# A gMLP layer's biases as 32-row products, and its spatial product cut in two halves around the next V product

## The chip, the cores and the metric

The kernel runs on all 8 cores of one Trainium2 chip. Each core computes its own share and no core waits for another. The metric is the device time of the slowest core, in microseconds (us). The batch of 8 prompts and the 128 sample sequences are split over the cores: one prompt of 2048 positions and 16 sample sequences of 4 positions for each, 2112 positions (columns) in all.

## The reference

Two layers are computed. Layer 0 is a causal convolution module and layer 1 a chunked gMLP (spatial gating); each is followed by a SwiGLU FFN with D = 1024 and D_FF = 2816. The change lies in the mixer of layer 1:

```python
def _sgu_mixer(h, w_in, b_in, ln_g, ln_b, w_s, b_s, w_out, b_out):
    z = jax.nn.gelu(h @ w_in + b_in, approximate=False)          # (B, L, 2*D_SGU)
    u, v = z[..., :D_SGU], z[..., D_SGU:]
    v = _layernorm(v, ln_g, ln_b)
    vc = v.reshape(B, n, c, SGU_HEADS, SGU_HEAD_DIM)             # chunks of c = 128 positions, 8 heads of 128
    w = w_s[:, :c, :c] * mask                                    # (H, c, c) causal position mixing
    mixed = jnp.einsum('hts,bnshd->bnthd', w, vc) + jnp.transpose(b_s[:, :c])[:, :, None]
    out = (u * mixed.reshape(B, L, D_SGU)) @ w_out + b_out
    return out, v
```

## The kernel before, in words

Activations lie with features on the partitions and positions along the columns. The columns are cut into tiles t = 0 to 3 of 512 prompt positions and tile 4 of 64 sample positions. The residual `XT` is fp32; `HT` holds the bf16 operand of the next product. All matmuls are bf16. Every engine has its program written out by hand (functions `tensor`, `scalar`, `vector`, `gpsimd`, `sync`), and waits are semaphore events named by keys such as ("vm", t, ii, hf).

PSUM has 8 banks, handed out strictly in turn by `banks.take`. A product that takes a bank first waits until the event that emptied it for its former owner ("free").

The gMLP stage goes through groups g = 0 to 3, one per prompt tile; the sample tile goes with group 3. In order on TensorE, per group:

- **V product** (`v_product`, L732): for each chunk ii of 128 positions and each half hf of the 1024 V features, 8 matmuls of 512 columns (L747, positions stationary, weights moving), and a ninth (L748) that adds the bias: a 128x128 tile of ones (`ONES2`) against `BR[:, 1]`, of whose 128 rows only the first two are not zero (the bias as a high and a low bf16 part). So 8 banks of 9 matmuls for a tile.
- **V norm**: ScalarE applies Gelu into `V` (L1040), VectorE takes layer norm statistics and subtracts the mean (`v_norm`, L1416 to L1420), ScalarE scales into bf16 `VB` (`v_scale`, L1050 to L1064).
- **O product** of the group before (`o_product`), which is added to `XT` by `add_out` (L1446); then `squares`, `norm_stat` (L465), `root` (L941, L945) and `norm` (L1226) make the FFN's input of that tile, "f1".
- **U product** (`u_product`), 8 banks of 8 matmuls, with Gelu into `U` (L1073).
- **Spatial product** (`s_product`, L760): for each chunk i and each half hh of the heads one bank, with 4 pairs of 128-column matmuls: `VB` against the masked weights `WM` (L773), and `BL` against `BR[:, 0]` (L777), both 128 rows of which five are not zero, for the layer norm's shift and the spatial bias. The sample tile uses 64 rows of `VB` and of `BDB` (L773) and 128 rows of `ONES2` and `BRS` (L775), 64 columns each.
- **Gating**: VectorE multiplies a bank by `U` into `HT` (`spatial`, L1436), which empties the bank.

Group 0 is special: its V product goes through the first half of the features for all chunks, then the second. It comes right behind the last FFN slice of layer 0, whose last tile's down products hold all 8 banks until VectorE has added them to `XT` (L1403), and behind the statistic of tile 2 for the gMLP norm, which takes the first of these banks. Behind it come the statistic of tile 3 and the U product of tile 0.

Weights are loaded by the POOL queue, one block of 1 MB per product half, into a ring of 5 blocks; a block's load is issued when the block five places before is marked done. The constant rows `BR`, `BL`, `BRS` are prepared during the FFN of layer 0 (`split_rows`, `split_sums`). The SP queue carries the small constant loads and then the sample's V output, which waits for "vn" (L1989).

Of the kernel before, what the change touches and what calls it, by code (L numbers as in the profile page):

```python
# [9 lines left out]
ALU = mybir.AluOpType  # L10
# [184 lines left out]
def build(known=None):  # L195
# [225 lines left out]
    def view_kn(i, cols=512):  # L421
        return ring(i)[:, 0:8 * cols].rearrange("p (k n) -> p k n", k=8)
# [4 lines left out]
    def block_ready(i):  # L427
        return "rbs%d" % (i % NRING), i


    def tensor(pe):
# [297 lines left out]
                norm_stat(after, order[-1])  # L729
            over(thirds, ("dm", l, LAST, order[-1], 7))  # L730

        def v_product(g, t):  # L732
            nb = 64 if t == 4 else 128
            pe.wait_ge(*n.at("ht", "sg", t, 7))
            blocks = range(1 if t == 4 else 4)
            for ii, hf in ([(ii, hf) for hf in range(2) for ii in blocks] if t == 0 else
                           [(ii, hf) for ii in blocks for hf in range(2)]):
                iv = BLOCK_AT[("v", g, hf)]
                if ii == 0:
                    pe.wait_ge(*n.at(*block_ready(iv)))  # L740
                b, before = banks.take(("vm", t, ii, hf))
                pe.wait_ge(*n.at("free", *before))
                if t == 0 and ii == 0 and hf == 0:
                    pe.wait_ge(*n.at("br"))
                wv = view_kn(iv)
                for k in range(8):
                    pe.matmul(PS[b][:nb, :], ht(t, k, None, ii * 128, nb), wv[:, k, :], start=(k == 0), stop=False)  # L747
                pe.matmul(PS[b][:nb, :], ONES2[:, :nb], BR[:, 1, hf * 512:(hf + 1) * 512], start=False,  # L748
                          stop=True).then_inc(*n.tick("vm", t, ii, hf))

        def u_product(g, group, half):
            iu = BLOCK_AT[("u", g, half)]
            pe.wait_ge(*n.at(*block_ready(iu)))
            wu = view_kn(iu)
            for c in range(4 * half, 4 * half + 4):
                for t in group:
                    product(("umm", t, c), [(wu[:, k, (c % 4) * 128:(c % 4) * 128 + 128], ht(t, k)) for k in range(8)], TILES[t][1])
            n.mark(("done", iu), ("umm", group[-1], 4 * half + 3))

        def s_product(t):  # L760
            nb = 64 if t == 4 else 128
            if t == 0:
                pe.wait_ge(*n.at("bl"))
            for i in range(1 if t == 4 else 4):
                vb = VB[4] if t == 4 else VB[i]
                pe.wait_ge(*n.at("vb", t, i))
                for hh in range(2):
                    b, before = banks.take(("sm", t, i, hh))
                    pe.wait_ge(*n.at("free", *before))
                    for hj in range(4):  # L770
                        h = hh * 4 + hj
                        o = PS[b][:, hj * 128:hj * 128 + nb]
                        pe.matmul(o, vb[:nb, h * 128:(h + 1) * 128], BDB[:, h, :] if t == 4 else WM[:, h, :], start=True, stop=False)  # L773
                        if t == 4:
                            ins = pe.matmul(o, ONES2[:, :], BRS[:, h, :], start=False, stop=True)  # L775
                        else:
                            ins = pe.matmul(o, BL[:, h * 128:(h + 1) * 128], BR[:, 0, h * 128:(h + 1) * 128], start=False, stop=True)  # L777
                    ins.then_inc(*n.tick("sm", t, i, hh))

        def o_product(g, group, half, between=None):  # L780
            io = BLOCK_AT[("o", g, half)]
# [102 lines left out]
        norm_stat("sg", 3)  # L884
        u_product(0, [0], 0)
        u_product(0, [0], 1)
        s_product(0)
        for g in (1, 2):
            v_product(g, g)
            for hf in range(2):  # L890
                n.mark(("done", BLOCK_AT[("v", g, hf)]), ("vm", g, 3, 1))
            o_product(g - 1, [g - 1], 0)
            o_product(g - 1, [g - 1], 1)
            u_product(g, [g], 0)
            u_product(g, [g], 1)
            s_product(g)
            norm_stat("f1", g - 1)
        v_product(3, 3)
        v_product(3, 4)
        for hf in range(2):  # L900
            n.mark(("done", BLOCK_AT[("v", 3, hf)]), ("vm", 4, 0, 1))
        o_product(2, [2], 0)
        u_product(3, [3, 4], 0)
        u_product(3, [3, 4], 1)
        s_product(3)
        s_product(4)
        o_product(2, [2], 1)
        o_product(3, [3, 4], 0)
        norm_stat("f1", 2)
# [11 lines left out]
    def scalar(act):  # L921
# [262 lines left out]
                    gate(0, s, j, t)  # L1184
        last_slice(0, "sg")

        for g in range(3):
            v_gelu(g)
            if g > 0:
                squares("f1", g - 1)  # L1190
            else:
                root("sg", 3)
            v_scale(g)
            u_gelu([g], 0)
            u_gelu([g], 1)
            if g > 0:
                root("f1", g - 1)
        v_gelu(3)
        v_scale(3)
        v_gelu(4)  # L1200
        u_gelu([3, 4], 0)
# [19 lines left out]
    def vector(dve):  # L1221
# [14 lines left out]
        def norm(site, t, cs=range(8)):  # L1236
            if 0 in cs:
                rstd(site, t)
            for c in cs:
                apply(site, t, c)  # L1240
# [163 lines left out]
                              op=ALU.add).then_inc(*n.tick("xd", l, s, t, m))  # L1404
            n.mark(("free", "dm", l, s, t, m), ("xd", l, s, t, m))

        def v_norm(t):
            nb = 64 if t == 4 else 128
            for ii in range(1 if t == 4 else 4):
# [18 lines left out]
        def spatial(t):  # L1428
            nb = 64 if t == 4 else 128
            for i in range(1 if t == 4 else 4):  # L1430
                for hh in range(2):
                    dve.wait_ge(*n.at("sm", t, i, hh))
                    if i == 0 and hh == 0:
                        dve.wait_ge(*n.at("ug", t, 7))
                        dve.wait_ge(*n.at("umm", t, 7))
                    dve.tensor_tensor(  # L1436
                        out=ht(t, hh * 4, hh * 4 + 4, i * 128, nb),
                        in0=PS[banks.of[("sm", t, i, hh)]][:].rearrange("p (j n) -> p j n", j=4)[:, :, :nb],
                        in1=(U4 if t == 4 else U)[:, hh * 4:hh * 4 + 4, i * 128:i * 128 + nb],
                        op=ALU.mult).then_inc(*n.tick("us", t, i, hh))  # L1440
                    n.mark(("free", "sm", t, i, hh), ("us", t, i, hh))

        def add_out(t, m):
            w = TILES[t][1]
# [239 lines left out]
        dve.wait_ge(*n.at("bcb"))  # L1684
        v_norm(0)
        norm("sg", 3)
        spatial(0)
        for t in (1, 2):
            v_norm(t)
            for m in range(8):  # L1690
                add_out(t - 1, m)
            pair_sum("f1", t - 1)
            spatial(t)
            norm("f1", t - 1)
        v_norm(3)
        for m in range(4):
            add_out(2, m)
        v_norm(4)
        spatial(3)
        spatial(4)  # L1700
        for m in range(4, 8):
            add_out(2, m)
        for m in range(4):
# [146 lines left out]
    def sync(sp):  # L1850
# [134 lines left out]
        for idx, row in enumerate((rows_d[2:3, :], rows_d[0:1, :], bs_d[0:1, :])):  # L1985
            if idx > 0:
                sp.wait_ge(*n.at("b", 3, idx - 1))
            sp.dma_start(out=FS, in_=row.broadcast_to([5, D])).then_inc(*n.tickd("fsd", idx))
        sp.wait_ge(*n.at("vn"))  # L1989
        sp.dma_start(out=nv_o[:, :], in_=V[0][:64, :]).then_inc(*n.tickd("nvo"))  # L1990

# [113 lines left out]
```

## Time and profile before

| | us |
|---|---|
| median of 3 runs | 1462.16 (1461.49 to 1485.18) |
| the profiled execution | 1462.97 |
| its span, first to last instruction, slowest core | 1461.9 |
| spans of the 8 cores | 1456.6 to 1461.9 |
| TensorE busy in the span | 1409.3 (96%) |
| VectorE busy | 730.3 (50%) |
| ScalarE busy | 453.0 (31%) |

The mean granted TensorE clock is 0.989 to 0.991 on all cores. A matmul's shown duration includes the time in the pipeline, so matmuls overlap in the trace; what one costs in a stream is the distance from start to start. The gMLP stage runs from about 766 to 968 us of the span. In a timeline each line is the start, the duration, the engine, the kernel line, the operation with output and inputs, the shapes and the count, and in brackets the idle time before it and who ended it.

### The profile page before, as it was taken

To read this page: it belongs to the slowest core of one execution; us is meant where nothing else is said; L and a number is where in the kernel's file an instruction comes from. 1 tells how busy PE (TensorE), PEld (TensorE's weight loads), DVE (VectorE), ACT (ScalarE), POOL (GpSimd) and SP (SyncE) were. 2 spreads that over 40 slices of the span, in tenths; PEclk is the share of its full clock that TensorE was granted. 3 is DMA by queue.
4 is the path that set the end of the run, shared out by engine and by line. 5 is a ranking of instruction groups with operands and counts; after the bars stand their busy time and mean duration, and the time that the engine had idled before them with its cause. 6 is when DMAs were issued, how large, how long until landed. Compare 5 with 4: busy or idle time off the path is not lost.

```text
span 1461.9 us, 23406 instructions; the slowest of 8 cores (1456.6 to 1461.9 us)
## 1 busy us (share of the span) xinstructions
PE 1409.3 (96%) x8504; PEld 697.0 (48%) x8504; DVE 730.3 (50%) x1169; ACT 453.0 (31%) x679; POOL 49.0 (3%) x105
## 2 busy tenths in 40 slices
PE   5899969999999999999999999999999999999996
PEld 2366554344444444445444455544444444444554
DVE  3654368655526463144477565443624313425358
ACT  4644365641110101100446346542010111010254
POOL 0110000000000000000000000000000000000000
PEclk9999979999999999999999999999999999999998
DMA  9685799133204030213027577840313013111005
GB/s 216 129 179 160 197 244 194 24 59 59 76 1 87 2 58 15 55 33 59 1 58 137 97 126 132 151 88 0 65 24 58 15 18 70 26 33 30 1 32 207
DMA packets 58844, 117.53 MB, mean 80 GB/s; under 512 B 4479, under 2 KB 42879, under 8 KB 51022
## 3 DMA queue, kind: packets, MB, share of 16 engines
q0 software_dynamic: 12672, 67.77, 26.4%
q1 hardware_dynamic: 46062, 48.27, 11.1%
q8 instruction: 72, 1.18, 0.3%
q14 instruction: 38, 0.31, 0.1%
HBM read 161.05 MB, written 24.44 MB: 127 GB/s over the span
## 4 chain that ended last, share of the span: by engine, by line
PE 89%; DVE 4%; DMA 3%; issue 2%; ACT 2%; SPq 0%; DVEq 0%; ACTq 0%; POOLq 0%
PE ps L437 70%; PE ps L514 6%; PE ps L747 4%; PE ps L549 2%; PE ps L465 1%; DMA XT<-xt 1%; PE ps L628 1%; DMA GA<-gsc 1%; PE ps L612 1%; DVE HT L1226 1%; PE ps L449 1%; DVE CH L1341 1%; DVE YF L1734 1%; PE ps L485 1%; PE ps L773 1%
## 5 line engine op out<-in xcount | busy, mean ns | idle before, releaser
L437 PE MATMUL ps<-HT,RB 128*128 128x512 bf16 (+1 forms) x3392 | 728.8, 375 | 0.0
L437 PEld LDWEIGHTS ps<-HT,RB 128*128 128x128 bf16 x3392 | 328.4, 98 | 377.6 <-issue 0.7
L437 PE MATMUL ps<-HID,RB 128*128 128x512 bf16 (+1 forms) x1440 | 306.8, 375 | 0.3 <-DVE HID L1392 0.3
L1403 DVE TENSOR_TENSOR XT<-ps,XT 128x512 f32<-128x512 f32 (+1 forms) x328 | 218.7, 678 | 77.2 <-PE ps L437 76.4
L437 PEld LDWEIGHTS ps<-HID,RB 128*128 128x128 bf16 x1440 | 140.3, 98 | 161.8 <-issue 0.6
L1392 DVE TENSOR_TENSOR HID<-ps,SGB 128x512 bf16<-128x512 f32 (+2 forms) x114 | 64.7, 581 | 227.7 <-PE ps L437 210.1
L1392 DVE TENSOR_TENSOR HID<-ps,SG 128x512 bf16<-128x512 f32 (+1 forms) x110 | 64.0, 595 | 204.2 <-PE ps L437 172.8
L1028 ACT ACTIVATE SGB<-ps 128x512 f32<-128x512 f32 (+2 forms) x114 | 57.6, 509 | 341.0 <-PE ps L437 340.1
L1028 ACT ACTIVATE SG<-ps 128x512 f32<-128x512 f32 (+1 forms) x110 | 57.2, 521 | 336.6 <-PE ps L437 335.2
L933 ACT ACTIVATE HT<-XT 128x1024 bf16<-128x1024 f32 (+2 forms) x64 | 80.3, 1267 | 101.8 <-PE ps L437 41.4
L1226 DVE SCALAR_TENSOR_TENSOR HT<-XT,VEC,RSTD 128x512 bf16<-128x512 f32 x112 | 75.8, 747 | 44.5 <-ACT RSTD L945 44.5
L514 PE MATMUL ps<-HT,RA 128*128 128x512 bf16 x416 | 91.1, 379 | 0.0
L514 PEld LDWEIGHTS ps<-HT,RA 128*128 128x128 bf16 x416 | 40.3, 98 | 48.2
L747 PE MATMUL ps<-RB,HT 128*128 128x512 bf16 x256 | 60.5, 379 | 0.3 <-DVE HT L1436 0.3
L1256 DVE SCALAR_TENSOR_TENSOR GST<-ps,VEC,SIG 128x512 bf16<-128x512 f32 x32 | 24.0, 751 | 62.0 <-ACT SIG L952 62.0
L628 PE MATMUL ps<-HT,RP 128*128 128x512 bf16 x192 | 45.0, 391 | 3.7 <-ACT RSTD L941 1.3
L549 PE MATMUL ps<-GA,WTB 128*128 128x256 bf16 x320 | 45.1, 278 | 3.2 <-DMA GA<-gsc 2.2
L465 PE MATMUL ps<-HT,ONESM 128*128 128x512 bf16 (+1 forms) x132 | 33.2, 380 | 14.7 <-ACT HT L933 14.6
L952 ACT ACTIVATE SIG<-ps,VEC 128x512 f32<-128x512 f32 (+1 forms) x40 | 23.6, 610 | 66.0 <-PE ps L514 61.0
L747 PEld LDWEIGHTS ps<-RB,HT 128*128 128x128 bf16 x256 | 24.8, 98 | 30.7 <-issue 1.4
L1436 DVE TENSOR_TENSOR HT<-ps,U 128x512 bf16<-128x512 f32 x32 | 19.5, 683 | 31.2 <-ACT U L1073 20.9
L1446 DVE SCALAR_TENSOR_TENSOR XT<-ps,VEC,XT 128x512 f32<-128x512 f32 x32 | 23.6, 750 | 21.0 <-PE ps L437 20.9
(172 smaller groups left out, 918.2 us busy)
## 6 DMA issues: line engine op xcount, KB each, us to landing
RB<-w_in POOLq DMA_DIRECT2D x16, 1024.0 KB, 12.9
RB<-w_gate POOLq DMA_DIRECT2D x10, 1024.0 KB, 12.2
RB<-w_up POOLq DMA_DIRECT2D x10, 1024.0 KB, 12.8
RB<-w_down POOLq DMA_DIRECT2D x10, 1024.0 KB, 9.2
RB<-w_out POOLq DMA_DIRECT2D x8, 1024.0 KB, 15.1
csc<-STG SPq DMA_DIRECT2D x12, 544.0 KB, 9.4
y_p<-YF SPq DMA_DIRECT2D x6, 1024.0 KB, 4.4
CH<-csc SPq DMA_DIRECT2D x8, 576.0 KB, 7.0
```

Source lines behind the costliest of these rows:

```text
L437: ins = pe.matmul(PS[b][:, :cols], w, x, start=(i == 0), stop=(i == len(pairs) - 1))
L465: ins = pe.matmul(PS[b][:, :w], ONESM[:], ht(t, c), start=(c == 0), stop=(c == last))
L514: ins = pe.matmul(PS[b][:, :w], RA[W_SLOT[c]][:, i, k, :], x, start=(k == 0), stop=(k == 7))
L549: pe.matmul(o, wt[:, g % 2, s, :], ga[:, g, 4 - s:4 - s + UP].rearrange("p (a u) -> p a u", a=2), start=(s == 0), stop=(s == NSH - 1))
L628: ins = pe.matmul(PS[b][:, :w], RP[m // 2][:, k, (m % 2) * 128:(m % 2) * 128 + 128], ht(t, k), start=(k == 0), stop=(k == 7))
L747: pe.matmul(PS[b][:nb, :], ht(t, k, None, ii * 128, nb), wv[:, k, :], start=(k == 0), stop=False)
L933: act.activation(out=ht(t, c0, c1), in_=xtile(t, c0, c1), func=AF.Square).then_inc(*n.tick("sqa", site, t, c0))
L1028: act.activation(out=sg[:, :w], in_=PS[banks.of[("gm", l, s, j, t)]][:, :w], func=AF.Silu) \
L1226: dve.scalar_tensor_tensor(out=ht(t, c), in0=xtile(t, c), scalar=vcol(GAIN[site], c), in1=rstd_of(site, t), op0=ALU.mult, op1=ALU.mult).th ...
L1256: ins = dve.scalar_tensor_tensor(out=g[:, :, 64 * t:64 * t + 64], in0=a1[:].rearrange("p (q u) -> p q u", q=NPH), scalar=vcol(V_B1A, c), i ...
L1392: dve.tensor_tensor(out=HID[l][:, j, t0:t0 + w], in0=PS[banks.of[("um", l, s, j, t)]][:, :w], in1=sg[:, :w], op=ALU.mult).then_inc(*n.tick ...
L1403: dve.tensor_tensor(out=xtile(t, m), in0=PS[banks.of[("dm", l, s, t, m)]][:, :w], in1=xtile(t, m), op=ALU.add).then_inc(*n.tick("xd", l, s ...
```

## The change

Six parts, all in the gMLP stage of layer 1:

1. The rows of `BL` and `BR` are copied three times, to partitions 32, 64 and 96, by six small DMAs on the SP queue (event "rows4").
2. `v_product` works in batches of four banks: it waits for all four, issues four bias products of 32 rows and 512 columns, one in each group of 32 rows and each into its own bank, and then the four times 8 matmuls. The sample's batch has two banks.
3. `s_product` works in halves of four heads: one bank now holds one head's four chunks (512 columns). Again four banks are waited for, four bias products of 32 rows and 512 columns come first, then 16 matmuls of 128 columns. `spatial` goes by heads.
4. The spatial product's two halves alternate with the two batches of the next group's V product. `norm_stat("f1", g - 1)` comes behind the second batch.
5. The sample's spatial product uses 64 rows on both sides.
6. ScalarE and VectorE get a new order: `v_scale` before the squares, U's Gelu before the next V's Gelu, the root behind that; `v_norm` is split in two halves of two chunks, each behind half of `spatial`; `norm("f1", g - 1)` comes behind the second.

```diff
-        def v_product(g, t):
+        def v_product(g, t, parts=(0, 4)):
             nb = 64 if t == 4 else 128
-            pe.wait_ge(*n.at("ht", "sg", t, 7))
...
-                for k in range(8):
-                    pe.matmul(PS[b][:nb, :], ht(t, k, None, ii * 128, nb), wv[:, k, :], start=(k == 0), stop=False)
-                pe.matmul(PS[b][:nb, :], ONES2[:, :nb], BR[:, 1, hf * 512:(hf + 1) * 512], start=False,
-                          stop=True).then_inc(*n.tick("vm", t, ii, hf))
+            if t == 0:
+                pe.wait_ge(*n.at("rows4"))
+            for first in parts[:1 if t == 4 else 2]:
+                batch = order[first:first + 4]
+                places = [banks.take(("vm", t, ii, hf)) for ii, hf in batch]
+                for b, before in places:
+                    pe.wait_ge(*n.at("free", *before))
+                for r, ((ii, hf), (b, _)) in enumerate(zip(batch, places)):
+                    pe.matmul(PS[b][:nb, :], ONES2[32 * r:32 * r + 32, :nb], BR[32 * r:32 * r + 32, 1, hf * 512:(hf + 1) * 512],
+                              start=True, stop=False)
+                if first == 0:
+                    pe.wait_ge(*n.at("ht", "sg", t, 7))
+                for (ii, hf), (b, _) in zip(batch, places):
...
+                    for k in range(8):
+                        ins = pe.matmul(PS[b][:nb, :], ht(t, k, None, ii * 128, nb), wv[:, k, :], start=False, stop=(k == 7))
+                    ins.then_inc(*n.tick("vm", t, ii, hf))
-        def s_product(t):
...
+        def s_product(t, hh):
+            if hh == 0:
+                for i in range(4):
+                    pe.wait_ge(*n.at("vb", t, i))
+            heads = range(4 * hh, 4 * hh + 4)
+            places = [banks.take(("sm", t, h)) for h in heads]
+            for b, before in places:
+                pe.wait_ge(*n.at("free", *before))
+            for r, (h, (b, _)) in enumerate(zip(heads, places)):
+                pe.matmul(PS[b][:, :].rearrange("p (i n) -> p i n", i=4), BL[32 * r:32 * r + 32, h * 128:(h + 1) * 128],
+                          BR[32 * r:32 * r + 32, 0, h * 128:(h + 1) * 128].unsqueeze(1).broadcast_to([32, 4, 128]),
+                          start=True, stop=False)
+            for h, (b, _) in zip(heads, places):
+                for i in range(4):
+                    ins = pe.matmul(PS[b][:, i * 128:i * 128 + 128], VB[i][:, h * 128:(h + 1) * 128], WM[:, h, :],
+                                    start=False, stop=(i == 3))
+                ins.then_inc(*n.tick("sm", t, h))
...
+        def s_sample():
...
+                    pe.matmul(o, VB[4][:64, h * 128:(h + 1) * 128], BDB[:, h, :], start=True, stop=False)
+                    ins = pe.matmul(o, ONES2[:64, :], BRS[:64, h, :], start=False, stop=True)
...
+        for g in range(3):
+            if g > 0:
+                o_product(g - 1, [g - 1], 0)
+                o_product(g - 1, [g - 1], 1)
+                u_product(g, [g], 0)
+                u_product(g, [g], 1)
+            s_product(g, 0)
+            v_product(g + 1, g + 1, (0,))
+            s_product(g, 1)
+            v_product(g + 1, g + 1, (4,))
+            if g > 0:
+                norm_stat("f1", g - 1)
...
+        v_gelu(0)
+        root("sg", 3)
         for g in range(3):
-            v_gelu(g)
+            v_scale(g)
             if g > 0:
                 squares("f1", g - 1)
-            else:
-                root("sg", 3)
-            v_scale(g)
             u_gelu([g], 0)
             u_gelu([g], 1)
+            v_gelu(g + 1)
             if g > 0:
                 root("f1", g - 1)
-        v_gelu(3)
...
+        for g in range(3):
+            if g > 0:
+                for m in range(8):
+                    add_out(g - 1, m)
+                pair_sum("f1", g - 1)
+            spatial(g, range(4))
+            v_norm(g + 1, range(2))
+            spatial(g, range(4, 8))
+            v_norm(g + 1, range(2, 4))
+            if g > 0:
+                norm("f1", g - 1)
...
+        sp.wait_ge(*n.at("b", 4, 0))
+        sp.wait_ge(*n.at("bl"))
+        for r in range(1, 4):
+            sp.dma_start(out=BL[32 * r:32 * r + 5, :], in_=BL[0:5, :]).then_inc(*n.tickd("rows4", r, 0))
+            sp.dma_start(out=BR[32 * r:32 * r + 5, :, :], in_=BR[0:5, :, :]).then_inc(*n.tickd("rows4", r, 1))
+        n.mark(("rows4",), ("rows4", 3, 1))
         sp.wait_ge(*n.at("vn"))
```

Group 3 has no V product to alternate with: after V(3) comes the sample's V product, O(2) first half, U(3) with U of the sample, then both halves of the spatial product in a row, then the sample's.

## Rows read from the trace of the kernel before

**Rows 1.** The page: busy time per engine, and the chain that ended last.
```profile
PE 1409.3 (96%) x8504; PEld 697.0 (48%) x8504; DVE 730.3 (50%) x1169; ACT 453.0 (31%) x679; POOL 49.0 (3%) x105
PE 89%; DVE 4%; DMA 3%; issue 2%; ACT 2%; SPq 0%; DVEq 0%; ACTq 0%; POOLq 0%
```

**Rows 2.** TensorE's waits from 764 to 975 us: who, for whom, total, times, longest.
```profile
PE ps L747 <- DVE HT L1436: 0.3, 1, 0.3
```

**Rows 3.** Groups by form, 764 to 975 us: line, operation, shapes, count, busy, mean ns.
```profile
L777 PE MATMUL ps<-BR,BL 128*128 128x128 bf16 x128 | 15.2, 219 | 0.0
...
L748 PE MATMUL ps<-BR,ONES 128*128 128x512 bf16 x32 | 12.1, 379 | 0.0
```

**Rows 4.** Timeline, group 0: V product, statistic, U, spatial, V of tile 1.
```profile
764.73 4.87 DVE L1403 TENSOR_TENSOR XT<-ps,XT 128x512 f32<-128x512 f32 x8
...
766.30 1.89 PE L747 MATMUL ps<-RB,HT 128*128 128x512 bf16 x8
...
781.84 1.89 PE L465 MATMUL ps<-HT,ONESM 128*128 128x512 bf16 x8
...
796.24 4.73 ACT L1073 ACTIVATE U<-ps,VEC 128x512 f32<-128x512 f32 x8
797.38 0.22 PE L773 MATMUL ps<-WM,VB 128*128 128x128 bf16 x1
797.44 0.22 PE L777 MATMUL ps<-BR,BL 128*128 128x128 bf16 x1
...
801.15 4.88 DVE L1436 TENSOR_TENSOR HT<-ps,U 128x512 bf16<-128x512 f32 x8 [4.63 <-PE ps L777]
...
801.98 1.89 PE L747 MATMUL ps<-RB,HT 128*128 128x512 bf16 x8 [0.26 <-DVE HT L1436]
...
817.52 27.79 PE L437 MATMUL ps<-HT,RB 128*128 128x512 bf16 x128
```

**Rows 5.** Timeline, VectorE and ScalarE behind the V product of tile 0 and tile 1.
```profile
779.54 1.28 DVE L1416 BATCH_NORM_STATS2 STAT<-V 128x6 f32<-128x512 f32 x2
...
782.43 1.28 DVE L1416 BATCH_NORM_STATS2 STAT<-V 128x6 f32<-128x512 f32 x2
...
817.78 0.60 ACT L1040 ACTIVATE V<-ps 128x512 f32<-128x512 f32 x1 [1.29 <-PE ps L748]
```

**Rows 6.** Timeline, group 2: first matmul of the spatial product, and ScalarE before it.
```profile
878.94 3.71 ACT L933 ACTIVATE HT<-XT 128x2048 bf16<-128x2048 f32 x2 [13.22 <-PE ps L437]
...
890.34 4.73 ACT L1073 ACTIVATE U<-ps,VEC 128x512 f32<-128x512 f32 x8
892.49 0.22 PE L773 MATMUL ps<-WM,VB 128*128 128x128 bf16 x1
```

**Rows 7.** Timeline, the sample's V product (stationary tile of 64 columns) and the U product behind it.
```profile
912.30 1.91 PE L747 MATMUL ps<-RB,HTS 128*64 128x512 bf16 x8
...
916.31 8.81 PE L437 MATMUL ps<-HT,RB 128*128 128x512 bf16 x40
...
924.95 0.40 PE L437 MATMUL ps<-HTS,RB 128*128 128x64 bf16 x8
```

**Rows 8.** Timeline, end of the spatial product of tile 3, and the sample's, 64 and 128 rows in turn.
```profile
937.78 3.24 ACT L1073 ACTIVATE U<-ps,VEC 128x512 f32<-128x512 f32 x8
...
942.42 0.22 PE L777 MATMUL ps<-BR,BL 128*128 128x128 bf16 x1
942.58 0.20 PE L773 MATMUL ps<-BDB,VB 64*128 64x64 bf16 x1
942.71 0.20 PE L775 MATMUL ps<-BRS,ONES 128*128 128x64 bf16 x1
...
944.62 5.56 PE L437 MATMUL ps<-HT,RB 128*128 128x512 bf16 x25
```

**Rows 9.** Last write of `BR`; the SP queue's longest wait.
```profile
L1605 DVE CAST BR<-ps x2: 679/679/679, 567.1 to 569.8; 1x512 bf16<-1x512 f32 x2
...
SPq L1989 <- DVE V L1425: 441.8, 1, 441.8
```

More of the change, by code:

```diff
@@ L730, in last_slice @@
             over(thirds, ("dm", l, LAST, order[-1], 7))
-        def v_product(g, t):
+        def v_product(g, t, parts=(0, 4)):
             nb = 64 if t == 4 else 128
-            pe.wait_ge(*n.at("ht", "sg", t, 7))
             blocks = range(1 if t == 4 else 4)
[L736 to L745, printed above, removed]
-                for k in range(8):
-                    pe.matmul(PS[b][:nb, :], ht(t, k, None, ii * 128, nb), wv[:, k, :], start=(k == 0), stop=False)
-                pe.matmul(PS[b][:nb, :], ONES2[:, :nb], BR[:, 1, hf * 512:(hf + 1) * 512], start=False,
-                          stop=True).then_inc(*n.tick("vm", t, ii, hf))
+            order = [(ii, hf) for hf in range(2) for ii in blocks] if t == 0 else [(ii, hf) for ii in blocks for hf in range(2)]
+            if t == 0:
[11 more added lines that the diff above has]
+                for (ii, hf), (b, _) in zip(batch, places):
+                    iv = BLOCK_AT[("v", g, hf)]
+                    if ii == 0:
+                        pe.wait_ge(*n.at(*block_ready(iv)))
+                    wv = view_kn(iv)
+                    for k in range(8):
+                        ins = pe.matmul(PS[b][:nb, :], ht(t, k, None, ii * 128, nb), wv[:, k, :], start=False, stop=(k == 7))
+                    ins.then_inc(*n.tick("vm", t, ii, hf))
@@ L758, in u_product @@
             n.mark(("done", iu), ("umm", group[-1], 4 * half + 3))
-        def s_product(t):
[L761 to L775, printed above, removed]
-                        else:
-                            ins = pe.matmul(o, BL[:, h * 128:(h + 1) * 128], BR[:, 0, h * 128:(h + 1) * 128], start=False, stop=True)
-                    ins.then_inc(*n.tick("sm", t, i, hh))
+        def s_product(t, hh):
[15 more added lines that the diff above has]
+                ins.then_inc(*n.tick("sm", t, h))
+            if hh == 1:
+                n.mark(("sm", t, 3, 1), ("sm", t, 7))
@@ new lines, in s_sample @@
+        def s_sample():
+            pe.wait_ge(*n.at("vb", 4, 0))
+            for hh in range(2):
+                b, before = banks.take(("sm", 4, 0, hh))
+                pe.wait_ge(*n.at("free", *before))
+                for hj in range(4):
+                    h = hh * 4 + hj
+                    o = PS[b][:, hj * 128:hj * 128 + 64]
+                    pe.matmul(o, VB[4][:64, h * 128:(h + 1) * 128], BDB[:, h, :], start=True, stop=False)
+                    ins = pe.matmul(o, ONES2[:64, :], BRS[:64, h, :], start=False, stop=True)
+                ins.then_inc(*n.tick("sm", 4, 0, hh))
@@ L886, in tensor @@
         u_product(0, [0], 1)
[L887 to L898, printed above, removed]
+        for g in range(3):
[10 more added lines that the diff above has]
+                norm_stat("f1", g - 1)
+            if g < 2:
+                for hf in range(2):
+                    n.mark(("done", BLOCK_AT[("v", g + 1, hf)]), ("vm", g + 1, 3, 1))
         v_product(3, 4)
@@ L904, in tensor @@
         u_product(3, [3, 4], 1)
-        s_product(3)
-        s_product(4)
+        s_product(3, 0)
+        s_product(3, 1)
+        s_sample()
         o_product(2, [2], 1)
@@ L1185, in scalar @@
         last_slice(0, "sg")
+        v_gelu(0)
+        root("sg", 3)
         for g in range(3):
-            v_gelu(g)
+            v_scale(g)
             if g > 0:
                 squares("f1", g - 1)
-            else:
-                root("sg", 3)
-            v_scale(g)
             u_gelu([g], 0)
             u_gelu([g], 1)
+            v_gelu(g + 1)
             if g > 0:
                 root("f1", g - 1)
-        v_gelu(3)
         v_scale(3)
@@ L1405, in add_down, with v_norm @@
             n.mark(("free", "dm", l, s, t, m), ("xd", l, s, t, m))
-        def v_norm(t):
+        def v_norm(t, blocks=range(4)):
             nb = 64 if t == 4 else 128
-            for ii in range(1 if t == 4 else 4):
+            for ii in [0] if t == 4 else blocks:
                 i = 4 if t == 4 else ii
@@ L1426, in v_norm, with spatial, spatial_sample @@
                                          op0=ALU.mult, op1=ALU.add).then_inc(*n.tick("vn"))
[L1428 to L1441, printed above, removed]
+        def spatial(t, heads):
+            for h in heads:
+                dve.wait_ge(*n.at("sm", t, h))
+                if h == 0:
+                    dve.wait_ge(*n.at("ug", t, 7))
+                    dve.wait_ge(*n.at("umm", t, 7))
+                dve.tensor_tensor(out=ht(t, h), in0=PS[banks.of[("sm", t, h)]][:], in1=U[:, h, :],
+                                  op=ALU.mult).then_inc(*n.tick("us", t, h))
+                n.mark(("free", "sm", t, h), ("us", t, h))
+            if 7 in heads:
+                n.mark(("us", t, 3, 1), ("us", t, 7))
+        def spatial_sample():
+            for hh in range(2):
+                dve.wait_ge(*n.at("sm", 4, 0, hh))
+                if hh == 0:
+                    dve.wait_ge(*n.at("ug", 4, 7))
+                    dve.wait_ge(*n.at("umm", 4, 7))
+                dve.tensor_tensor(
+                    out=ht(4, hh * 4, hh * 4 + 4), in0=PS[banks.of[("sm", 4, 0, hh)]][:].rearrange("p (j n) -> p j n", j=4)[:, :, :64],
+                    in1=U4[:, hh * 4:hh * 4 + 4, :], op=ALU.mult).then_inc(*n.tick("us", 4, 0, hh))
+                n.mark(("free", "sm", 4, 0, hh), ("us", 4, 0, hh))
         def add_out(t, m):
@@ L1686, in vector @@
         norm("sg", 3)
[L1687 to L1695, printed above, removed]
+        for g in range(3):
[9 more added lines that the diff above has]
+                norm("f1", g - 1)
         for m in range(4):
@@ L1698, in vector @@
         v_norm(4)
-        spatial(3)
-        spatial(4)
+        spatial(3, range(8))
+        spatial_sample()
         for m in range(4, 8):
```

## The prediction, as it was put on record

> **What bounds the kernel.** I read the page first: TensorE is busy for 96% of the span and makes up 89% of the chain that ended last, while VectorE has 50% and ScalarE 31% [rows 1]. So a change pays where it takes time from TensorE, or a wait. Then TensorE's waits in the gMLP stage: one of 0.3 us [rows 2]. The groups by form give what is to be removed: 128 spatial bias matmuls and 32 for V of the prompt tiles (two more for the sample) [rows 3]. Their mean durations include the pipeline, so I price by distances in the timeline. 72 matmuls of V(0) take 781.84 - 766.30 = 15.54 us, 0.216 each; a block's eight without the bias take 1.73 [rows 4]. A 128-column matmul costs 0.0555 (797.38 to 797.44, rounded [rows 4]; 64 of them fill 3.55 us). In a stream, 64 columns cost 0.03 ((0.40 - 0.19) / 7) [rows 7].
>
> **The new bias batch.** Four matmuls of 32 rows and 512 columns in four row groups do not occur in the trace. The nearest rows are the sample's spatial products, where 64 and 128 rows alternate: start to start is 0.13 us for 64 columns [rows 8] against 0.03 in a stream [rows 7]. The step from the last 128-column matmul to the first 64-row one is 0.16, also 0.10 over its 0.055 [rows 8]. So a change of row layout costs 0.104, and a batch has two, into 32 rows and back. TensorEngine Tiling in the Trainium skill (Tiling Modes, Key Properties) says that changing the tiling mode drains the engine; by that rule, the trace agrees, at 0.104 each, and without such a drain the sum below would be about -8.4 instead.
>
> For the four products I take one stream of 512 columns, 0.216, plus three steps of 0.03 for the later three: 0.305. With two switches the batch costs 0.51 us. Bounds: 0.22, when neither switches nor steps cost; and 0.21 + 4 x 0.216 = 1.07, when the four run one behind the other. I take 0.51, since the switch is measured here and the four write to four banks. The Trainium skill, TensorE: Matmul & The Clock Gate (Part 3), gives 3.07x for four such products. As an estimate from that page they would take 4 x 0.216 / 3.07 = 0.28, the batch 0.49 and the sum -4.8; no row here shows four row groups.
>
> **V batch**: four bias matmuls (0.86) go, 0.51 comes: -0.35, and the batch is 0.51 + 32 x 0.216 = 7.42. **Half a spatial product**: 16 bias matmuls (0.89) go, 0.51 comes: -0.38, and the half is 1.40.
>
> **Group 0.** The V batch now waits for four banks at once. They come from the additions that start at 764.73, 0.61 apart, 0.68 long [rows 4]; the norm statistic has the first bank, so the batch needs the fifth addition: 764.73 + 4 x 0.61 + 0.68 = 767.85. From VectorE's end to TensorE's start is 0.15 (801.15 + 0.68 to 801.98 [rows 4]). Biases start at 768.0 where the product started at 766.30: a new wait of 1.7 us. V(0) ends at 768.0 + 2 x 7.42 = 782.84, not 781.84; statistic and U product move by 1.0, so U ends at 798.4. V's chain on VectorE starts at 779.54 and takes 2.89 per chunk [rows 5], bound by itself, so U's Gelus stay at 796.24 to 800.97 [rows 4]. The first half of the spatial product needs four of them: 798.76, and ends at 800.16. V(1)'s first batch needs all eight: 800.97 + 0.15 = 801.12, again a wait, of 1.0. Then 7.42, 1.40 and 7.42 end at 817.36. Before it was 817.52 [rows 4]: **-0.16**. The gain of this group (some 3 us) goes into two waits.
>
> **Groups 1 and 2.** There before was no wait, so the whole saving counts if the new orders hold: 2 x 0.35 + 2 x 0.38 = 1.46 each, **-2.92**. What must hold, with X as the end of the U product:
> - A bank is free 0.26 (end of a V block at 817.52 to its Gelu at 817.78) + 0.60 + 0.15 = 1.01 behind its product's end [rows 4, 5]. V batches need it 1.40 behind (the half spatial product is between): margin 0.4. This takes Gelus that keep up. Before they did not: in group 2 they end at 890.34 + 4.73 = 895.07, 2.6 us behind 892.49 [rows 6], since `v_scale` and two table loads came between squares and Gelu. They now come ahead of the squares, hidden under the O product.
> - `v_norm` of two chunks now stands ahead of the second four heads. Chunk 1 is ready at X + 1.40 + 7.42 + 0.86 = X + 9.7 and takes at most 2.89, four heads 2.4: X + 15. The O product asks at 2 x 8.82 + 0.43 = X + 18.07. Margin 3 us. Moved squares, root and norm feed only the FFN.
>
> The moved statistic costs what it did. Its bank comes from the fifth head, X + 13.2, asked for at X + 17.6. Weight blocks are marked done by the same matmul as before.
>
> **The sample's V**: two bias matmuls (0.43) become 0.21 + 0.25 = 0.46; the step between 128- and 64-column stationary tiles (912.30 to 916.31 holds 18 matmuls of 3.89 and 0.1 [rows 7]) stays once into, once out of. I take **-0.1**.
>
> **Group 3.** Both halves in a row. The second needs the last four of the Gelus that start at 937.78 and take 3.24 [rows 8]: 941.02 + 0.15 + 1.40 = 942.57, where it ended at 942.42 + 0.06 = 942.48: **+0.1**. ScalarE, not TensorE, sets this one.
>
> **The sample's spatial product**: from 942.48 to 944.62 for 16 matmuls [rows 8]. With 64 rows on both sides: two switches and 16 x 0.03 = 0.69. **-1.45**. Nearly a third of the gain, from the smallest edit.
>
> **Row copies**: `BR` is written last at 569.8 and SP sits in a wait of 441.8 us for the sample's V [rows 9]; six small copies lie some 190 us ahead of their use. Nothing.
>
> **Sum**: -0.16 - 2.92 - 0.1 + 0.1 - 1.45 = -4.5 us. The profiled execution takes 1462.97 (its span is 1461.9) and would take 1458.4; the median of runs is 0.8 lower, so 1457.6. Clock is full in these stretches and nothing here alters it.
>
> **Rivals.**
> - *Serial row groups* (the change does not do what it says): the batch costs 1.07. V(0) ends at 784.0, U at 799.5, V(1) at 819.4: +1.9; groups 1 and 2: -1.46 + 4 x 0.56 = +0.8 each; sample's V +0.1; group 3 +1.0; sample -1.45. Together +3.1: 1465.3, slower than before. It decides from a batch of about 0.86 up (4.5 us over 13 batches on the path is 0.35 above 0.51). For it: no row shows two row groups at once. Against it: they share no row and no bank.
> - *Late Gelus*: the squares still hold ScalarE, U's last Gelu ends at X + 2.6 as in [rows 6], and each V batch behind it waits 1.3 us in groups 1 and 2: -4.5 + 2.6 = -1.9, 1460.3. For it: squares wait for the last addition of the O product, itself behind VectorE's norm of another tile. Against it: the last addition lies about 1 us behind the O product's end, the second square takes 1.86 [rows 6] and one table load follows, so the Gelus start early in the 13.8 us of the U product, and its banks fill every 1.73 us while a Gelu takes 0.59. It counts once the Gelu is over 0.4 us late.
> - *Cheap switches*: the 0.10 belongs to short matmuls and 512 columns hide it; batch 0.22. Groups 1 and 2 -2.6 each, group 0 -1.0 (its waits stay), the rest -2.2: -8.4, 1453.8. Against it, the layout must empty the array. If a drain were the whole tail of a 512-column matmul, 0.379 - 0.216 = 0.16 [rows 3], the batch costs 0.63 and the sum is -2.9.
>
> **Chances and range.** Forecast (-6 to -3) 0.60, cheap switches 0.11, late Gelus or another bank wait 0.14, serial 0.13, something else 0.02. The bounds are 1453.8 and 1465.3; I give 1454 to 1464.5. The likeliest case's own range is 1456 to 1459.5. A measurement of this kernel tells about 2%, 29 us, from no change, and no case comes near it: faster 0.01, same 0.98, slower 0.01.
>
> **What the profile would show.** Bias groups `32*128 32x512` in fours that start within 0.1 us of one another (0.216 apart: serial); 0.4 to 0.6 us from the first of them to the first 128-row matmul; TensorE idle about 1.7 us at V(0) and 1 us before V(1)'s first batch, released by VectorE and by ScalarE; no idle in groups 1 and 2; from the first spatial matmul of group 2 to the product behind V(3) 18.1 to 18.4 us, not 912.30 - 892.49 = 19.8 [rows 6, 7]; the sample's 16 matmuls in 0.7 us. I am wrong if a batch costs over 0.86, or if TensorE shows new waits of over 1 us in groups 1 or 2.

## The result, and the profile after

| | before | after |
|---|---|---|
| median of 7 runs, us | 1462.16 | 1457.35 |
| ratio, with 95% interval | | 0.9971 (0.9962 to 0.9980) |
| profiled execution | 1462.97 | 1457.43 |
| die 0, mean span of its four cores, both run on another chip, later | 1458.75 | 1452.53 |

The forecast was 1457.6. The gain is real (the interval excludes no change), but smaller than the 2% by which a kernel counts as faster here. On another chip the ratio was 0.9966 (0.9951 to 0.9980).

Executions in a second, slower state (that of 1485.18 is one) are left out of the ratios and the means, and since on that other chip, where most experiments ran too, die 1 stood at 0.98 where die 0 has 0.99 and set the slowest core, I compare small differences there by die 0.

The timeline of TensorE in the changed kernel answers to [rows 4]; this is the same core 1 (start, duration, engine, line, operation, shapes, count, and in brackets the idle time before it and who ended it):

```profile
765.52 0.59 PE L465 MATMUL ps<-HT,ONESM 128*128 128x512 bf16 x2
767.60 0.40 PE L744 MATMUL ps<-BR,ONES 32*128 32x512 bf16 x4 [1.48 <-DVE XT L1424]
767.93 7.08 PE L754 MATMUL ps<-RB,HT 128*128 128x512 bf16 x32
774.95 0.39 PE L744 MATMUL ps<-BR,ONES 32*128 32x512 bf16 x4
775.27 7.08 PE L754 MATMUL ps<-RB,HT 128*128 128x512 bf16 x32
782.19 1.89 PE L465 MATMUL ps<-HT,ONESM 128*128 128x512 bf16 x8
...
798.47 0.40 PE L775 MATMUL ps<-BR,BL 32*128 32x512 bf16 x4 [0.57 <-ACT U L1095]
798.80 1.07 PE L780 MATMUL ps<-WM,VB 128*128 128x128 bf16 x16
800.78 0.40 PE L744 MATMUL ps<-BR,ONES 32*128 32x512 bf16 x4 [0.92 <-ACT U L1095]
...
816.74 27.79 PE L437 MATMUL ps<-HT,RB 128*128 128x512 bf16 x128
844.46 0.40 PE L775 MATMUL ps<-BR,BL 32*128 32x512 bf16 x4
...
861.70 0.59 PE L465 MATMUL ps<-HT,ONESM 128*128 128x512 bf16 x2
862.13 4.05 PE L437 MATMUL ps<-HT,RB 128*128 128x512 bf16 x18
```

Four bias products fit in 0.40 us where one alone takes 0.38, so they start almost together (all four within 0.01 us). The first starts at 774.95, the first 128-row matmul behind it at 775.27 or 0.33 later, and the last matmul of the V batch before it ends its 0.216 us slot at 774.85: **a batch costs 0.10 + 0.33 = 0.43 us**. The three waits that the prediction put into group 0 are there: 1.48, 0.57 and 0.92 us. The spatial product of group 1, which starts at 844.46, has none.

The start of group 2's spatial product, and the end of the stage, answering to [rows 7, 8]:

```profile
889.85 0.39 PE L775 MATMUL ps<-BR,BL 32*128 32x512 bf16 x4
...
907.62 0.40 PE L744 MATMUL ps<-BR,ONES 32*64 32x512 bf16 x2
907.95 3.64 PE L754 MATMUL ps<-RB,HTS 128*64 128x512 bf16 x16
911.52 8.81 PE L437 MATMUL ps<-HT,RB 128*128 128x512 bf16 x40
...
937.73 0.20 PE L794 MATMUL ps<-BDB,VB 64*128 64x64 bf16 x1
937.77 0.19 PE L795 MATMUL ps<-BRS,ONES 64*128 64x64 bf16 x1
...
938.30 13.99 PE L437 MATMUL ps<-HT,RB 128*128 128x512 bf16 x64
```

The sixteen matmuls of the sample's spatial product now start 0.03 us apart and take 0.57 us together, not 2.04.

**The stage as a yardstick.** From the statistic ahead of V(0) to the second half of O(2), core 1 takes 938.30 - 765.52 = 172.78 us ("the stage" from here on), where it took 944.62 - 765.87 = 178.75 (its first line before was `765.87 0.60 PE L465`). That is -5.97 us. Cores 0 to 3 agree on this distance within 0.3 us, while the stage's own start differs by 6 us from core to core, so this distance shows tenths of a microsecond which the whole time does not. Behind it 517.3 us remain in both kernels: nothing is given back. By place, always start to start:

| piece | forecast | measured |
|---|---|---|
| group 0, the statistic ahead of V(0) to the first O product | -0.16 | -0.43 |
| group 1 | -1.46 | -1.96 |
| group 2 | -1.46 | -1.94 |
| sample's V | -0.1 | -0.11 |
| U(3) and the spatial product of tile 3 | +0.1 | -0.06 |
| sample's spatial product | -1.45 | -1.47 |
| sum | -4.5 | -5.97 |

### The profile page after: what moved, and what is told of

Read it like the earlier page. It is cut to its first block, busy times and chain, and to the rows that moved or that the text cites. A ratio compares the mean times of both kernels' runs of the same rounds, so it can differ in the third digit from the quotient of the medians.

```text
span 1454.7 us, 23088 instructions; the slowest of 8 cores (1449.1 to 1455.6 us)
## 1 busy us (share of the span) xinstructions
PE 1391.5 (96%) x8279; PEld 687.0 (47%) x8408; DVE 730.4 (50%) x1169; ACT 449.3 (31%) x675; POOL 48.8 (3%) x105
## 4 chain that ended last, share of the span: by engine, by line
PE 88%; DVE 4%; issue 3%; ACT 2%; DMA 2%; SPq 0%; DVEq 0%; ACTq 0%
PE ps L437 70%; PE ps L514 6%; PE ps L754 4%; PE ps L549 2%; PE ps L465 1%; PE ps L628 1%; PE ps L485 1%; DVE HT L1247 1%; DMA GA<-gsc 1%; PE ps L612 1%; PE ps L449 1%; DVE CH L1362 1%; DVE XT L1400 1%; DVE YF L1765 1%; DMA XT<-xt 1%
## 5 line engine op out<-in xcount | busy, mean ns | idle before, releaser
L437 PE MATMUL ps<-HT,RB 128*128 128x512 bf16 (+1 forms) x3312 | 721.2, 375 | 4.3 <-issue 0.2
L754 PE MATMUL ps<-RB,HT 128*128 128x512 bf16 x248 | 56.0, 379 | 0.5 <-issue 0.2
L465 PE MATMUL ps<-HT,ONESM 128*128 128x512 bf16 (+1 forms) x124 | 31.9, 380 | 13.6 <-ACT HT L955 13.1
L1062 ACT ACTIVATE V<-ps 128x512 f32<-128x512 f32 (+1 forms) x34 | 19.9, 597 | 41.2 <-PE ps L754 41.2
```

The costliest lines, as they stand in the source:

```text
L437: ins = pe.matmul(PS[b][:, :cols], w, x, start=(i == 0), stop=(i == len(pairs) - 1))
L465: ins = pe.matmul(PS[b][:, :w], ONESM[:], ht(t, c), start=(c == 0), stop=(c == last))
L754: ins = pe.matmul(PS[b][:nb, :], ht(t, k, None, ii * 128, nb), wv[:, k, :], start=False, stop=(k == 7))
```

## The experiments

All stages below are of core 3, which met no stretch at lower clock in any of these profiles; before it has 178.73 and after 172.74. Each time is compared with runs of the kernel before in the same session.

| kernel | stage | against before | ratio of times (95%) | die 0 against before |
|---|---|---|---|---|
| changed kernel, again | 172.78 | -5.95 | 0.9966 (0.9951 to 0.9980) | -6.2 |
| one row group | 181.21 | +2.48 | 1.0024 (1.0004 to 1.0043) | +3.1 |
| two row groups | 175.27 | -3.46 | 0.9988 (0.9973 to 1.0004) | -3.7 |
| 128 rows | 178.33 | -0.40 | 1.0001 (0.9981 to 1.0020) | -0.6 |
| sample alone | 177.27 | -1.46 | 0.9982 (0.9962 to 1.0003) | -1.8 |
| squares first | 174.04 | -4.69 | 0.9965 (0.9946 to 0.9984) | -4.8 |
| squares first, table put back | 175.35 | -3.38 | 0.9956 (0.9939 to 0.9974) | -3.0 |
| not halved | 176.04 | -2.69 | 0.9992 (0.9981 to 1.0003) | -2.8 |
| V(0) in pairs | 172.71 | -6.02 | 0.9984 (0.9970 to 0.9997) | -6.4 |
| shared scaling | 171.09 | -7.64 | 0.9976 (0.9959 to 0.9992) | -7.5 |
| both | 170.63 | -8.10 | 0.9971 (0.9959 to 0.9983) | -8.2 |
| both, again | 170.66 | -8.07 | 0.9982 (0.9968 to 0.9996) | -8.0 |

The last column is the mean span of cores 0 to 3 over the runs less that of before. Its standard error is 0.3 to 0.6 us, and it follows the stage within 0.6 in every row.

### Are the four at once, and is it the rows?

```diff
-  pe.matmul(PS[b][:nb, :], ONES2[32 * r:32 * r + 32, :nb], BR[32 * r:32 * r + 32, 1, hf * 512:(hf + 1) * 512],
+  pe.matmul(PS[b][:nb, :], ONES2[0:32, :nb], BR[0:32, 1, hf * 512:(hf + 1) * 512],
```

and the same for `BL` and `BR[:, 0]` in `s_product`.

> The changed kernel, but all four bias products of a batch use rows 0 to 31, so one row group in place of four; same shapes, same banks, same two changes of row layout. My theory (the four run at once because they lie in four row groups): now they run one behind the other, 0.216 us apart, and a batch costs 0.10 + 4 x 0.216 + 0.10 = 1.07 us instead of 0.43. Groups 1 and 2 +2.6 us each, group 0 +2.2 (its first two waits swallow part), the sample's V +0.2, group 3 +1.0: about +8.5 us over the changed kernel, 1465.8, slower than before. Rival (the saving comes from banks of 512 columns and from biases ahead of the products, whatever the rows): the starts stay within 0.05 us and the time stays at 1457.

Measured: 1466.28 us, and a stage 8.47 us longer than the changed kernel's. TensorE's timeline of this kernel, core 1:

```profile
772.12 1.03 PE L744 MATMUL ps<-BR,ONES 32*128 32x512 bf16 x4
773.09 7.08 PE L754 MATMUL ps<-RB,HT 128*128 128x512 bf16 x32
```

The four now fill 1.03 us, and it is 0.97 to the next 128-row matmul, not 0.33. Same shapes, banks and layout changes; only the row group differs. So the saving is that row groups run at once. Then the middle case, `32 * (r % 2)` for `32 * r`:

> The changed kernel, the four bias products of a batch in row groups 0, 1, 0, 1. Theory (a row group holds one product at a time, different groups run at once): the batch takes two lots of 0.216, 0.65 us where four groups take 0.43 and one takes 1.07. Groups 1 and 2 +0.86 each, group 0 +0.65, group 3 +0.2: stage +2.6, 175.4 us. Rival (the array takes any mix of row groups only when all four follow in turn): 1.07 and a stage of 181.

Measured, core 3:

```profile
772.85 0.60 PE L744 MATMUL ps<-BR,ONES 32*128 32x512 bf16 x4
773.39 1.90 PE L754 MATMUL ps<-RB,HT 128*128 128x512 bf16 x8
```

0.54 + 0.10 = 0.64 us, and a stage of 175.27. One, two and four row groups give batches of 1.07, 0.64 and 0.43: 0.21 for two layout changes, and 0.216 per round of different row groups.

### What does the order alone do?

The bias products use `ONES2[:, :nb]`, `BR[:, 1, ...]` and `BL[:, ...]` with all 128 rows; the row copies are left out. Batches, banks and all engines' orders stay.

> The changed kernel with 128-row bias products in the same batches (rows beyond the first five are zero, so the row copies are gone too): the new order of all engines alone, with no row groups and no change of layout. The sample keeps its 64 rows. Batch 4 x 0.216 = 0.86 us in place of 0.43. Theory (order alone gains next to nothing, row groups carry the gain): groups 1 and 2 +1.7 each, group 0 +1.3, group 3 +0.5, about +5.2 over the changed kernel: 1462.5, the time of before to within 1 us, although the sample part alone gives 1.5. Rival (the order itself removed stalls): below 1460. A second rival: 128-row products are as dear as expected but the old kernel's 128-column bias matmuls were dearer than their start distances show; then also below 1461.

Measured: 1462.57 us, a stage 5.59 above the changed kernel's. TensorE's timeline, core 1:

```profile
763.63 1.02 PE L745 MATMUL ps<-BR,ONES 128*128 128x512 bf16 x4 [1.48 <-DVE XT L1425]
764.49 7.07 PE L755 MATMUL ps<-RB,HT 128*128 128x512 bf16 x32
```

This kernel has the sample's edit too, and that alone is -1.46 (next). So **the order alone costs about 1.1 us** (178.33 - 178.73 + 1.46). By place, on core 1: +0.9 in group 0, where the wait for four banks brings the 1.48 us at V(0), +0.6 in the U and spatial products of tile 3, and -0.2 in each of groups 1 and 2, where the statistic has moved (see below). Split up, the change is +1.1 for the order, -1.5 for the sample and -5.6 for the row groups. The last is what they bring inside this order; 32-row batches in the old order were not run.

### The sample's layout changes

In the kernel before:

```diff
-  ins = pe.matmul(o, ONES2[:, :], BRS[:, h, :], start=False, stop=True)
+  ins = pe.matmul(o, ONES2[:64, :], BRS[:64, h, :], start=False, stop=True)
```

> The kernel before with one edit: the sample's spatial bias uses 64 rows like its product, so the row layout no longer changes 16 times. Theory (each change costs 0.10 us and nothing hides it): the sixteen matmuls take 0.6 us instead of 2.0, the time falls by 1.5 to 1460.7. Rival (VectorE's gating behind it sets the pace of the O product's second half): TensorE waits for VectorE right behind, and the time stays at 1462.

Measured: 1460.56 us. TensorE's timeline, core 1:

```profile
938.95 0.20 PE L773 MATMUL ps<-BDB,VB 64*128 64x64 bf16 x1
938.99 0.19 PE L775 MATMUL ps<-BRS,ONES 64*128 64x64 bf16 x1
...
939.52 10.75 PE L437 MATMUL ps<-HT,RB 128*128 128x512 bf16 x49
```

0.57 us for sixteen matmuls, where before they took 2.04 [rows 8]. The stage is 1.46 shorter, all of the step's forecast, with no wait behind it. The ratio's interval (0.9962 to 1.0003) does not exclude no change; the stage shows it.

### Does ScalarE's order keep the Gelus early?

In the changed kernel `v_scale(g)` goes behind `squares("f1", g - 1)`.

> The changed kernel with ScalarE's old order of squares and V scaling: the squares of the tile before come ahead of v_scale, whose two table loads and 4.3 us then lie between squares and U's Gelu. Theory: U's last Gelu ends 2.6 us behind the U product again, the V batch behind the first half of the spatial product waits for its bank, +1.3 us in group 1 and in group 2, about +2.6 over the changed kernel, 1460. Rival (banks are in good time anyway): no wait in groups 1 and 2, 1457.4.

The expectation missed by half: the stage grows by 1.30 where 2.6 was expected, all of it in group 1. TensorE's timeline, core 1:

```profile
840.40 0.40 PE L775 MATMUL ps<-BR,BL 32*128 32x512 bf16 x4 [0.25 <-ACT U L1095]
...
842.72 0.40 PE L744 MATMUL ps<-BR,ONES 32*128 32x512 bf16 x4 [0.92 <-ACT U L1095]
...
886.78 0.39 PE L775 MATMUL ps<-BR,BL 32*128 32x512 bf16 x4
...
888.11 0.40 PE L744 MATMUL ps<-BR,ONES 32*128 32x512 bf16 x4
```

Group 1 waits 0.25 + 0.92 us, group 2 not at all. ScalarE's timeline of the same core tells why:

```profile
826.44 3.71 ACT L955 ACTIVATE HT<-XT 128x2048 bf16<-128x2048 f32 x2 [13.22 <-PE ps L437]
830.16 1.28 ACT L1072 ACT_TABLE_LOAD   x1
831.46 0.30 ACT L1072 ACTIVATE SDV<-MV,EPST 128x4 f32<-128x4 f32 x1
...
873.13 3.71 ACT L955 ACTIVATE HT<-XT 128x2048 bf16<-128x2048 f32 x2 [10.79 <-PE ps L437]
876.75 0.28 ACT L1072 ACTIVATE SDV<-MV,EPST 128x4 f32<-128x4 f32 x1
```

ScalarE loads a table of functions (`ACT_TABLE_LOAD`) when the next function is not in the one it holds. In group 1 such a load of 1.28 us stands between squares and scaling, in group 2 none: `root("f1", 0)`, which the change puts behind V's Gelu, left its table in place. To test that, one tiny Gelu behind this root puts the other table back:

> The run with the squares first, plus one tiny Gelu on ScalarE behind the root of group 1, so that the Ln table is no longer loaded when group 2's V scaling comes. Theory (in that run group 2 had no wait because the root, moved by the change, left its table in place and saved a load of 1.28 us, which group 1 had to pay): now group 2 waits as group 1 does, 0.25 + 0.92 us, and the stage is 1.2 longer, 175.2. Rival (group 2 is early for another reason, the order of VectorE's additions): the stage stays at 174.05.

Measured: a stage of 175.35, 1.31 more, and group 2 waits like group 1. ScalarE and TensorE, core 1:

```profile
876.46 3.71 ACT L955 ACTIVATE HT<-XT 128x2048 bf16<-128x2048 f32 x2 [9.27 <-PE ps L437]
880.19 1.28 ACT L1072 ACT_TABLE_LOAD   x1
...
890.44 0.40 PE L775 MATMUL ps<-BR,BL 32*128 32x512 bf16 x4 [0.26 <-ACT U L1095]
...
892.76 0.40 PE L744 MATMUL ps<-BR,ONES 32*128 32x512 bf16 x4 [0.92 <-ACT U L1095]
```

So ScalarE's new order is worth 2.6 us in all: 1.3 in each of two groups, of which one is still won with the old order of squares and scaling as long as the moved root saves its table load. That the time of the run with the squares first equals the changed kernel's (1457.27) is no contradiction: 1.3 us are 0.09%, inside the interval.

### What does halving hide?

Both halves of the spatial product stand in a row, then both V batches; VectorE gates eight heads and then takes four chunks of V's norm.

```diff
             s_product(g, 0)
-            v_product(g + 1, g + 1, (0,))
             s_product(g, 1)
+            v_product(g + 1, g + 1, (0,))
             v_product(g + 1, g + 1, (4,))
```

> The changed kernel with both halves of the spatial product in a row, and then both V batches (VectorE gates eight heads and then takes all four chunks of V's norm). Row groups, batches and everything else as in the changed kernel. Theory (halving serves to hide VectorE's gating of four banks, 2.5 us, under a V batch): V's first batch waits for the fourth gating, +1.0 us in group 1 and in group 2, +1.3 in group 0, about +3.3: 1460.7. Rival (eight banks are enough either way): no new wait, 1457.4.

Measured: the stage is 3.30 longer. TensorE and VectorE in group 1, core 3:

```profile
842.07 1.07 PE L780 MATMUL ps<-WM,VB 128*128 128x128 bf16 x16
844.07 0.40 PE L744 MATMUL ps<-BR,ONES 32*128 32x512 bf16 x4 [0.93 <-DVE HT L1455]
...
841.43 4.88 DVE L1455 TENSOR_TENSOR HT<-ps,U 128x512 bf16<-128x512 f32 x8 [8.84 <-PE ps L780]
```

The V batch waits for the fourth gating: 0.93 us in groups 1 and 2, 1.26 in group 0. In the changed kernel half a V product covers VectorE's work.

### Are group 0's waits on the path?

First V(0)'s wait of 1.48 us. For tile 0 the batches become two, two and four banks in place of four and four.

> The changed kernel, V(0)'s first batch cut in two pairs of banks, so that it waits for two of VectorE's additions and not for four. Theory (that wait costs nothing, because U's Gelus on ScalarE, behind V's norm and scaling, fix where the spatial product of group 0 can start): the 1.5 us wait at V(0) shrinks to 0.5, one more layout change costs 0.4, V(0) ends 0.7 us earlier, and the wait before the spatial product grows by the same 0.7: no change of the stage (within 0.2 us). Rival (the wait is on the path): 0.7 us less.

Measured: a stage of 172.71 against 172.74. TensorE's timeline, core 3:

```profile
762.98 0.39 PE L745 MATMUL ps<-BR,ONES 32*128 32x512 bf16 x2 [0.29 <-DVE XT L1425]
...
795.03 0.40 PE L776 MATMUL ps<-BR,BL 32*128 32x512 bf16 x4 [1.34 <-ACT U L1096]
...
797.35 0.40 PE L745 MATMUL ps<-BR,ONES 32*128 32x512 bf16 x4 [0.92 <-ACT U L1096]
```

The wait at V(0) falls from 1.48 to 0.29, and the one before the spatial product grows from 0.57 to 1.34. Then ScalarE, which sets that second wait:

```diff
-            for i in range(4):
+            for i in range(2 if t == 0 else 4):
                 act.wait_ge(*n.at("vc", t, i))
                 act.activation(out=VB[i][:, :], in_=V[i][:, :], func=AF.Copy, scale=SDV[:, i, :]).then_inc(*n.tick("vb", t, i))
...
         v_norm(0)
+        dve.wait_ge(*n.at("vr", 0))
+        for i in (2, 3):
+            dve.wait_ge(*n.at("vc", 0, i))
+            dve.tensor_scalar(out=VB[i][:, :], in0=V[i][:, :], scalar1=SDV[:, i, :], scalar2=None,
+                              op0=ALU.mult).then_inc(*n.tick("vbd", i))
+            n.mark(("vb", 0, i), ("vbd", i))
         norm("sg", 3)
```

> The changed kernel, with two of the four V scalings of group 0 moved from ScalarE to VectorE (ahead of its norm of tile 3). U's Gelus then start 2.1 us earlier. Theory (ScalarE is what group 0 waits for): the two waits of 0.57 and 0.92 us before the spatial product and before V(1)'s first batch vanish, the stage is 1.5 us shorter, 1455.8. Rival (VectorE, two scalings later, now holds up its gating and so the second half's banks): the waits move to VectorE and the stage stays.

Measured: a stage of 171.09, 1.65 less. And both edits together:

> Both: V(0)'s first batch in pairs, and the shared scaling. Theory: once ScalarE is early, the wait at V(0) does lie on the path, so the pairs now bring what they did not bring alone: 1.5 + 0.75 less 0.35 for a rest of a wait on U's last Gelu: 1.9 to 2.0 us less than the changed kernel, 1455.4. If the pairs are worthless in any case, the stage equals that with the shared scaling alone.

Measured: 170.63, 2.11 less than the changed kernel, 0.46 less than with the shared scaling alone. So the pairs are worth nothing while ScalarE is late, and 0.46 once it is not. ScalarE, VectorE and TensorE of group 0 in the repeated run, core 3:

```profile
785.42 2.19 ACT L1087 ACTIVATE VB<-V,SDV 128x1024 bf16<-128x1024 f32 x2
785.89 1.41 DVE L1719 TENSOR_SCALAR VB<-V,SDV 128x1024 bf16<-128x1024 f32 x2
...
788.92 4.74 ACT L1096 ACTIVATE U<-ps,VEC 128x512 f32<-128x512 f32 x8
792.15 0.40 PE L776 MATMUL ps<-BR,BL 32*128 32x512 bf16 x4
...
793.81 0.40 PE L745 MATMUL ps<-BR,ONES 32*128 32x512 bf16 x4 [0.26 <-ACT U L1096]
```

Then the changed kernel and this one on one chip:

> The changed kernel once more, on the chip of the two that follow, so that they can be compared with it directly. Stage (from the statistic ahead of V(0) to the second half of O(2)) 172.8 us as before, time 1457 to 1458 where the kernel before has 1462.

> Shared scaling and V(0) in pairs again, beside the changed kernel on one chip. The stage of 170.6 us was 2.15 below the changed kernel's 172.8, so the time should be 2 us lower, 1455.3, and 6 to 8 below the kernel before. If what is won in the stage is lost again at the start of the FFN, the time equals the changed kernel's.

The stage repeats (172.78 and 170.66), and die 0's mean span is 1452.5 with a standard error of 0.4 for the changed kernel, 1450.8 and 0.3 for this one: 1.7 us less. The expected 2 us in the time of the slowest core, which lay on die 1, did not come: the ratios to the kernel before are 0.9966 and 0.9982, so by the metric this version came out the slower of the two, with intervals that overlap. It is better in the stage and on die 0; that it is faster by the metric isn't shown.

## Why the prediction was right, and where its steps missed

**The bias batch** was the term that was mis-sized: 0.51 forecast, 0.43 measured. The two layout changes are right, 0.10 each. The three steps of 0.03 for the later products do not exist: the four start within 0.02 us. At 12 to 13 batches on the path this makes 1.0 of the 1.4 us by which the stage gained more than the sum. Two of the signs listed in the forecast missed for the same reason: the first 128-row matmul stands 0.33 us behind the first bias product, not 0.4 to 0.6, and group 2 takes 907.62 - 889.85 = 17.8 us from its spatial product to the product behind V(3), not 18.1 to 18.4. The Trainium skill (TensorEngine Tiling, Tiling Modes, Key Properties) says that a change of tiling mode drains TensorE; these traces agree for 32 rows too, at 0.10 us each. The estimate by the speedup of 3.07 from the Trainium skill (TensorE: Matmul & The Clock Gate, Part 3), 0.28 for the four and 0.49 for the batch, is too dear here as well: they take 0.23.

**The moved statistic** was costed as moving nothing, and it brought 0.2 us in each of groups 1 and 2, because before it stood where TensorE had to wait for banks. TensorE and VectorE in the kernel before, groups 1 and 2, core 1:

```profile
847.89 4.88 DVE L1436 TENSOR_TENSOR HT<-ps,U 128x512 bf16<-128x512 f32 x8 [10.46 <-ACT U L1073]
848.66 0.22 PE L777 MATMUL ps<-BR,BL 128*128 128x128 bf16 x1
848.84 0.59 PE L465 MATMUL ps<-HT,ONESM 128*128 128x512 bf16 x2
849.33 0.38 PE L747 MATMUL ps<-RB,HT 128*128 128x512 bf16 x1
...
895.24 4.88 DVE L1436 TENSOR_TENSOR HT<-ps,U 128x512 bf16<-128x512 f32 x8 [10.47 <-ACT U L1073]
896.18 0.59 PE L465 MATMUL ps<-HT,ONESM 128*128 128x512 bf16 x2
```

From start to start it is 0.18 us into the statistic and 0.49 out of it, where 0.055 and 0.43 would be dense. The statistic takes the bank that the first gating empties and the V product behind it the bank of the second. The first gating ends at 848.58 and the second 0.60 later, at 849.18 (each takes 0.69); the statistic starts 0.25 us behind the one, the V product 0.15 behind the other. Group 2 has the same two distances, and so has core 3 in both groups. So these were waits for VectorE, too short to appear among the waits of [rows 2], and the forecast's "there before was no wait" overlooked them. Behind a V batch the statistic has its bank in good time and takes exactly 0.43 (861.70 to 862.13).

**Group 0**: the new wait at V(0) was put at 1.7, the two others at 0.4 and 1.0. The profile's 1.48, 0.57 and 0.92 count from the end of a record, which lies some 0.16 us behind the end of its slot; from slot end to next start it is 1.65, 0.73 and 1.09, each with a change of layout of 0.10 in it. So the first and the third are right to 0.1, and the second is about 0.3 short. That the first costs nothing, because ScalarE fixes where the group goes on, was argued in the forecast and is shown by the pairs.

**Groups 1 and 2** of the changed kernel have no wait, as said. **Group 3 and the sample** came out within 0.2 and 0.02 us.

**The rivals.** Serial row groups: 1465.3 was worked out, and the run that forces them gave 1466.3. Late Gelus: not in the changed kernel. With ScalarE's old order of squares and scaling the mechanism appears, at half the price, since one of its two groups is spared by a table that stays loaded; this the forecast did not see. Cheap switches: refuted, a change of layout costs 0.10 with 512 columns too.

**The whole**: 1457.6 forecast, 1457.35 measured. That is closer than the sum deserves, and in part luck. The stage gained 6.0 us, not 4.5, and so did die 0 on average on the other chip (6.2), while the medians of the slowest core lie 4.8 apart, which a spread of 3 us over the runs of either kernel allows.

## What to carry to other kernels

Small bias products with few rows pay as a batch in four row groups and four banks when they replace more than two matmuls of 512 columns (the batch costs 0.43 us, as much as two of them; here it replaced four, 0.86); alternating row layouts matmul by matmul costs 0.10 us each time, and giving both operands the same rows removes it for nothing. Taking several banks at once turns a staggered hand-over into a wait for the last, so look at who empties them, and put half of another product in between if emptying the banks takes longer than the product that filled them. In group 0 a wait vanished only to reappear later, because another engine fixed where the group goes on: find that engine first, then the first wait begins to count.

## What the runs showed of the hardware that I had not expected

- Four 32-row products in four row groups start within 0.02 us, each with its own weights, and take 0.33 us to the next 128-row product, a change of layout included (0.23 + 0.10); the row group alone decides. In one group the same four are 0.216 apart, in two groups they go in two rounds.
- VectorE scales 128x1024 fp32 by a column into bf16 in 0.70 us (1.41 for two), ScalarE needs 1.1 (2.19 for two).
- ScalarE's square leaves the loaded table alone: between the root at 861.71 and the scaling's first function at 876.75 in the run with the squares first there is no load, and that saved 1.28 us in group 2.
